# Value pages multiplied one by one, and loads of eight slots in a weight stream

## The chip, the cores and the metric

The kernel runs on all 8 cores of one Trainium2 chip. Each core computes 32 of the 256 prompt tokens and one of the 8 sample sequences, and each reads all weights itself, so that every core moves about 289 MB. The metric is the device time of the slowest core in microseconds (us). Cores 0 and 1, 2 and 3, and so on are called a pair of neighbours here.

## The reference

One decoder layer for a prompt of 256 tokens and eight samples of 8 tokens with 2048 cached positions each. After an RMSNorm one input projection makes nine column blocks. Two branches follow, then a merge, an output projection and a SwiGLU FFN:

```python
u = rms_norm(x, norm_mix_pre) @ w_in
hq, hf, hi, hgate, dq, dk, dv, g_hg, g_da = split(u)
o_hg = hgrn2_recurrence(hq, hf, hi, lb, s0)         # gated linear recurrence, chunked
s = q @ k_all.T * DA_DH**-0.5 + bias                # two softmax maps a head
p = softmax(s); pd = p[map 0] - lam * p[map 1]
o_da = pd @ v_all                                   # 2048 cached keys and values, and the new ones
mixed = (sigmoid(g_hg) * (o_hg' @ w_branch_hg) + sigmoid(g_da) * (o_da' @ w_branch_da)) @ w_out
x = x + rms_norm(mixed); h = rms_norm(x)
x = x + rms_norm((silu(gate) * up) @ w_ffn_down)    # gate, up = split(h @ w_ffn_up)
```

The outputs are x, the new keys and values, and the recurrence states. The cached keys and values lie in pages of 128 positions, 16 pages to a sample, found by a page table.

## The kernel before

All inputs of a core come as one ordered stream of 536 items of 0.5 MB (128 partitions of 4096 B): 504 weight granules ("w", named by set and number, as I0 3) and, woven in between, the 16 pages of cached keys ("k") and 16 of cached values ("v"). A ring of slots in SBUF takes them in the order of a fixed list (SLOT); the slots are shared by all kinds. Up to item 127 the ring has 12 slots, from 128 on 14, from 222 on 26 and from 260 on 32. A load is asked for when its slots are free, and in order: the weights by SyncE (SP), the pages by an indirect load of GpSimd (POOL). Whoever waits holds up all that is behind it on its queue.

In phase one (items 0 to 207: the input projection) each weight granule is split into a high part by ScalarE (w_hi) and a rest by VectorE (w_lo, event lo_ready), four buffers of each, and TensorE multiplies both. Sets K, F, V, I are multiplied with the weights as the stationary side (24 matmuls a granule), the others with the tokens as the stationary side. A weight's slot is free again when w_lo is made. In phase two (from item 208: branch projections, output, FFN) TensorE reads the granules directly, two matmuls each; a slot is free when they have run (event granule_used).

Between the granules each engine has other work at fixed places of the stream (`run_to` on TensorE, `split.upto` on the others). For this change matter: the scores of the key pages, multiplied one by one; the softmax, whose transposed weights p_T are complete at V1 6; the value pages; the transposes of the past keys of the recurrence (past_keys, copied by kept_keys); and the transposes of value tokens (turn_tokens). They share the PSUM banks 6 and 7. A page's slot is free when TensorE has multiplied it (page_used).

The value pages are multiplied in groups of four: value_page (L1182) does nothing for three pages, and at the fourth waits for all four and multiplies them into bank 7. VectorE then adds the bank to a sum in SBUF (`added`), and only after that bank 7 may be used again. There are four such groups, at items 147, 161, 179 and 195, and past_keys and the next group wait for the additions in turn.

In phase two one DMA loads four slots that lie side by side (2 MB, rows of 16384 B in DRAM and in each partition), or two for the pieces of the ring that have but two; phase one loads two (1 MB, rows of 8192 B).

Of the kernel before, what the change touches and what calls it, by code (L numbers as in the profile page):

```python
# [13 lines left out]
P = 128  # L14
# [8 lines left out]
PAGE, PAGES, POOL = 128, 16, 160  # L23
# [55 lines left out]
for _name in list(SETS)[list(SETS).index("da0"):]:  # L79
# [11 lines left out]
          PLACE["w", "hg1", 0] + RING + FEW + WIDE + 2 * BUFS + 2: LAST_PAIR + EXTRA}  # L91
FOURS_FROM, FOURS_TO = PLACE["w", "da0", 0], len(STREAM) - 4
SLOT, _order, _at = [], list(range(RING)), 0
# [46 lines left out]
def at(name, q):  # L140

    return NUMBER["w", name, q]
# [5 lines left out]
def build(nc, w_stream, xT, x_pair, ck, cv, st, pt, g_pre, g_rows, hgw, lbl, lamv, table, c_ident, c_hot, c_pair,  # L148
          c_pick_s, c_pick_p, c_map, c_part, c_past, c_causal, c_rows, y, k_T, v_T, h_p, h_s):
    with ExitStack() as ctx:  # L150
# [218 lines left out]

        o_at = [ps[:, 7, 0:DV], ps[:, 7, DV:2 * DV], o_sum[:, 0:DV], o_sum[:, DV:2 * DV]]  # L370

# [112 lines left out]
        def _(act):  # L484
# [136 lines left out]
            copy(pT_own[2][:, :], ps[0:TILE_C, 7, 256:512], "own_pTc")  # L621
            split.upto(at("V1", 1) + 3)
            act.wait_ge(sem("smp_max"), 1)
            act.activation(s_all[:, :], s_all[:, :], ACT.Exp, bias=small[:, 17:18], accum_out=small[:, 18:19]).then_inc(sem("smp_p"), 1)
# [13 lines left out]
            lo_rows("ghg1", 1, 4, [("gate_out", 1)])  # L638
            split.upto(at("I0", 1) + 3)
            tokens("v", v_tok, 1, "A")  # L640
            split.upto(at("I0", 2) + 3)
            tokens("v", v_tok, 1, "B")
            gate_sigmoid(2, 1, sg_hg)
            split.upto(at("I0", 3) + 3)
            tokens("v", v_tok, 1, "C")
            split.upto(at("I0", 6) + 3)
            act.wait_ge(sem("kv_stored"), 16)
            kept_keys(0)
# [3 lines left out]
            kept_keys(1)  # L652
            split.upto(at("I1", 3) + 3)
            act.wait_ge(sem("decays"), 2)
            tokens("i", i_tok, 0, "A")
            split.upto(at("I1", 4) + 3)
            tokens("i", i_tok, 0, "B")
            gate_sigmoid(3, 0, sg_da)
            split.upto(at("I1", 5) + 3)
            tokens("i", i_tok, 0, "C")  # L660
            split.upto(at("I1", 6) + 3)
            act.wait_ge(sem("o_own"), 1)
            act.wait_ge(sem("o_added"), 4)
            for n in range(4):
# [77 lines left out]
        def _(dve):  # L742
# [247 lines left out]

            split.upto(at("V1", 7) + 1)
            dve.wait_ge(sem("hgate_sig"), 1)
# [6 lines left out]
            add_rows(sg_hg[LO_AT:PACK, :], 1, 4, 5, "gate_out")  # L999
            split.upto(at("I0", 1) + 3)  # L1000
            added(0)
            split.upto(at("I0", 4) + 3)
            added(1)
            dve.wait_ge(sem("a_pe"), 1)
# [6 lines left out]
            add_rows(sg_da[0:ROWS, :], 0, 4, 6, "gate_out")  # L1011
            split.upto(at("I1", 1) + 3)
            added(2)
            split.upto(at("I1", 4) + 3)
            added(3)
            split.upto(at("I1", 6) + 3)
            dve.wait_ge(sem("o_own"), 1)
# [103 lines left out]
        def _(pe):  # L1121
# [60 lines left out]
            def value_page(c):  # L1182

                if c % 4 < 3:
                    return
                pages = range(c - 3, c + 1)
                slots = [has_landed(pe, ("v", "V", n)) for n in pages]
                for event, n in (((("smp_pTc", 2),), (("o_added", 1),), (("o_added", 2), ("past_kept", 2)), (("o_added", 3), ("past_kept", 4)))[c // 4]):
                    pe.wait_ge(sem(event), n)
                if c == PAGES - 1:  # L1190
                    pe.wait_ge(sem("new_pTc"), 1)
                    pe.wait_ge(sem("turn_kept"), turn("v1"))
                for g in range(2):
                    for n, slot in zip(pages, slots):
                        for j in range(4):
                            h = 4 * g + j
                            ins = pe.matmul(ps[32 * j:32 * j + 32, 7, g * DV:g * DV + DV], p_T[:, n, 32 * g:32 * g + 32],
                                            slot[:, h * DV:h * DV + DV], start=n % 4 == 0, stop=n % 4 == 3 and n < PAGES - 1)
                        if g:
                            ins.then_inc(page_used, 1)  # L1200
                    if c == PAGES - 1:
                        for j in range(4):
                            h = 4 * g + j
                            ins = pe.matmul(ps[32 * j:32 * j + 32, 7, g * DV:g * DV + DV], p_new[:, 32 * g:32 * g + 32],
                                            v_tok[0][:, h * DV:h * DV + DV], start=False, stop=True)
                if c < PAGES - 1:
                    pe.wait_ge(page_used, PAGES + c + 1)
                    pe.sem_inc(sem("o_part"), 1)
                else:
                    ins.then_inc(sem("o_part"), 1)  # L1210
# [129 lines left out]

            run_to("I0", 1)
            pe.wait_ge(sem("stage_set"), 2)
            pe.wait_ge(sem("new_pTc"), 1)
            turn_tokens("v", 1, "A")
            run_to("I0", 2)
            turn_tokens("v", 1, "B")
            run_to("I0", 3)
            turn_tokens("v", 1, "C")

            run_to("I0", 4)  # L1350
            pe.wait_ge(sem("turn_kept"), turn("v1"))
            pe.wait_ge(sem("decays"), 2)
            for h in range(HEADS):
# [4 lines left out]

            run_to("I0", 6)
            pe.wait_ge(sem("a_T"), 1)  # L1360
            pe.wait_ge(sem("o_added"), 2)
            past_keys(0)

            run_to("I1", 2)
            pe.wait_ge(sem("past_kept"), 2)
            pe.wait_ge(sem("o_added"), 3)
            past_keys(1)

            run_to("I1", 3)
            pe.wait_ge(sem("stage_set"), 3)  # L1370
            pe.wait_ge(sem("past_kept"), 4)
            turn_tokens("i", 0, "A")
            run_to("I1", 4)
            turn_tokens("i", 0, "B")
            run_to("I1", 5)
            turn_tokens("i", 0, "C")

            run_to("I1", 6)
            pe.wait_ge(sem("o_added"), 4)
            for g in range(2):  # L1380
                for n in range(3):
                    for j in range(4):
                        h = 4 * g + j
                        ins = pe.matmul(ps[32 * j:32 * j + 32, 7, g * DV:g * DV + DV], pT_own[n][:, 32 * h:32 * h + 32],
                                        v_tok[n][:, h * DV:h * DV + DV], start=n == 0, stop=n == 2)
# [238 lines left out]
```

## Time and profile before

| | |
|---|---|
| Time, median of 3 runs (lowest to highest) | 885.04 us (883.83 to 887.93) |
| The profiled execution | 886.12 us |
| Its span from first to last instruction, slowest core (7) | 884.2 us |
| Spans of the other cores | 874.8 to 882.6 us |
| DMA, mean over the span | 327 GB/s, 289.18 MB |
| Busy on core 7: PE, DVE, ACT, POOL | 718.0, 309.3, 256.9, 64.4 us |

The profile is of one execution, with stretches of time counted from the first instruction of a core. PE is TensorE, DVE VectorE, ACT ScalarE, POOL GpSimd, SP the queue that issues the weight loads. The DMA share is the mean busy share of a core's 16 DMA engines, the clock that of TensorE as granted (1.00 is 2.4 GHz). Phase one ends at about 380 us.

### The profile page before, as it was taken

The page shows a single profiled execution, that of the slowest core. Times are in us where ns is not written, and L with a number is a line of the kernel's source. Part 1 is how long each engine was busy: PE and PEld are TensorE (multiplying, and loading weights), DVE is VectorE, ACT ScalarE, POOL GpSimd, SP SyncE. Part 2 cuts the span into 40 slices and gives each one's busy share as a digit, 9 for nine tenths or more (in the row PEclk, how much of TensorE's full clock was granted, in tenths as well). Part 3 has the DMA queues.
Part 4 walks back from the last instruction along what each step waited for, and adds up shares of the span by engine and source line. Part 5 has one row for each costly group of instructions (what it writes and reads, how often), then busy time and mean ns, then how long its engine had stood idle before and what let it go on. Part 6 is the DMA issues. An engine that isn't in the chain of part 4 may idle for free.

```text
span 884.2 us, 10270 instructions; the slowest of 8 cores (874.8 to 884.2 us)
## 1 busy us (share of the span) xinstructions
PE 718.0 (81%) x4284; PEld 423.0 (48%) x4284; DVE 309.3 (35%) x405; ACT 256.9 (29%) x340; POOL 64.4 (7%) x77
## 2 busy tenths in 40 slices
PE   6798999899999989899398867767778666776576
PEld 6786888688888778663133212212222121222122
DVE  6866887688977465623102000000000000000001
ACT  6755567465776354730001100000000000000000
POOL 1240121220113120000000000000000000000000
PEclk9999999989999999999688989888888999889889
DMA  8999999999999795999999999999999999999995
GB/s 267 294 318 328 333 319 337 339 323 338 342 348 320 236 339 213 323 341 329 351 338 351 336 341 343 348 345 347 343 346 339 348 348 342 348 343 348 338 341 212
DMA packets 35158, 289.18 MB, mean 327 GB/s; under 512 B 5025, under 2 KB 5121, under 8 KB 12710
## 3 DMA queue, kind: packets, MB, share of 16 engines
q1 hardware_dynamic: 27992, 266.75, 88.5%
q0 software_dynamic: 7120, 21.77, 7.7%
q8 instruction: 34, 0.56, 0.2%
q14 instruction: 12, 0.10, 0.0%
HBM read 285.91 MB, written 2.57 MB: 326 GB/s over the span
## 4 chain that ended last, share of the span: by engine, by line
DMA 41%; PE 9%; issue 2%; DVE 0%; ACT 0%; POOL 0%; DVEq 0%; SPq 0%
DMA raw_near<-w_stream 39%; PE ps L1157 9%; DMA g_halves<-g_rows 2%; PE ps L1473 1%; ACT junk L513 0%; PE ps L1458 0%; DVE mixed L1091 0%; DVE x1w L1093 0%; DVE mixed L1117 0%; DVEq L150 0%; POOL x_rows L479 0%; DMA h_s<-s 0%; POOL to_rows L480 0%; PE ps L1450 0%; ACT small L706 0%
## 5 line engine op out<-in xcount | busy, mean ns | idle before, releaser
L745 DVE TENSOR_TENSOR w_lo<-raw_near,w_hi 128x1024 fp32r<-128x1024 f32 x168 | 199.7, 1221 | 78.5 <-ACT w_hi L490 77.9
L490 ACT ACTIVATE w_hi<-raw_near 128x1024 fp32r<-128x1024 f32 x168 | 169.9, 1051 | 118.4 <-DMA raw_near<-w_stream 59.1
L1142 PE MATMUL ps<-x_hi,w_hi 128*128 128x264 f32 x512 | 136.5, 300 | 23.4 <-ACT w_hi L490 17.3
L1142 PE MATMUL ps<-x_lo,w_hi 128*128 128x264 f32 x512 | 132.4, 292 | 0.0
L1142 PEld LDWEIGHTS ps<-x_hi,w_hi 128*128 128x128 f32 x512 | 100.6, 197 | 31.2 <-ACT w_hi L490 19.5
L1157 PE MATMUL ps<-raw_near,in_b 128*64 128x512 f32 x336 | 88.5, 672 | 26.5 <-DMA raw_near<-w_stream 26.4
L1142 PEld LDWEIGHTS ps<-x_lo,w_hi 128*128 128x128 f32 x512 | 100.9, 197 | 0.8
L1103 DVE SCALAR_TENSOR_TENSOR gu<-ps,small,sig 104x256 f32<-104x256 f32 x11 | 5.3, 484 | 254.0 <-ACT sig L728 254.0
L1147 PE MATMUL ps<-w_hi,pack_a 128*104 128x512 f32 x224 | 71.4, 400 | 5.3 <-ACT w_hi L490 5.1
L1142 PE MATMUL ps<-x_hi,w_lo 128*128 128x264 f32 x512 | 74.0, 288 | 0.0
L1147 PE MATMUL ps<-w_lo,pack_a 128*104 128x512 f32 x224 | 71.9, 402 | 2.5 <-DVE w_lo L745 2.5
L1157 PE MATMUL ps<-raw_split,in_b 128*64 128x512 f32 x208 | 55.1, 680 | 20.2 <-DMA raw_split<-w_stream 20.2
L1142 PEld LDWEIGHTS ps<-x_hi,w_lo 128*128 128x128 f32 x512 | 67.8, 192 | 0.2 <-DVE w_lo L745 0.2
L1157 PEld LDWEIGHTS ps<-raw_near,in_b 128*64 128x64 f32 x336 | 26.0, 153 | 80.1 <-issue 61.9
L728 ACT ACTIVATE sig<-ps,small 104x256 f32<-104x256 f32 x11 | 5.2, 474 | 170.0 <-PE ps L1157 170.0
L1157 PE MATMUL ps<-raw_near,hid 128*64 128x512 f32 x144 | 35.3, 640 | 14.8 <-DMA raw_near<-w_stream 14.8
L1147 PEld LDWEIGHTS ps<-w_lo,pack_a 128*104 128x104 f32 x224 | 37.4, 171 | 19.8 <-DVE w_lo L745 6.6
L1111 DVE TENSOR_TENSOR x1w<-ps,w_rows 104x512 f32<-104x512 f32 x2 | 1.4, 692 | 128.6 <-ACT junk L513 128.6
L1157 PEld LDWEIGHTS ps<-raw_split,in_b 128*64 128x64 f32 x208 | 16.9, 154 | 58.1 <-issue 44.3
L1147 PEld LDWEIGHTS ps<-w_hi,pack_a 128*104 128x104 f32 x224 | 34.9, 169 | 14.8 <-ACT w_hi L490 6.9
L513 ACT ACTIVATE junk<-ps 104x512 f32<-104x512 f32 x4 | 2.4, 596 | 129.7 <-PE ps L1157 129.7
L1157 PE MATMUL ps<-raw_wide,in_b 128*64 128x512 f32 x112 | 28.6, 658 | 12.7 <-DMA raw_wide<-w_stream 12.7
(302 smaller groups left out, 598.6 us busy)
## 6 DMA issues: line engine op xcount, KB each, us to landing
raw_near<-w_stream SPq DMA_DIRECT2D x80, 1024.0 KB, 13.0
raw_near<-w_stream SPq DMA_DIRECT2D x32, 2048.0 KB, 44.5
raw_split<-w_stream SPq DMA_DIRECT2D x20, 2048.0 KB, 45.0
raw_wide<-w_stream SPq DMA_DIRECT2D x10, 2048.0 KB, 44.6
raw_extra<-w_stream SPq DMA_DIRECT2D x9, 2048.0 KB, 43.1
raw_few<-w_stream SPq DMA_DIRECT2D x15, 1024.0 KB, 31.4
raw_last<-w_stream SPq DMA_DIRECT2D x9, 1024.0 KB, 41.3
raw_near<-w_stream SPq DMA_DIRECT2D x12, 512.0 KB, 17.1
```

The source lines that it names most:

```text
L490: act.activation(w_hi[n % BUFS][:, :], slot[:, :], ACT.Copy).then_inc(hi_ready, 1)
L513: return act.activation(dst, src, ACT.Square, accum_out=to)
L728: act.activation(sig[0:PACK, :], ps[0:PACK, ROW_BANK[f"up{s}"], 0:256], ACT.Sigmoid, scale=small2[0:PACK, 3:4]).then_inc(sem("up_sig"), 1)
L745: dve.tensor_tensor(w_lo[n % BUFS][:, :], raw[SLOT[PLACE[WEIGHTS[n]]]][:, :], w_hi[n % BUFS][:, :].bitcast(F32), ALU.subtract).then_inc(lo ...
L1103: chain(dve.scalar_tensor_tensor(gu[0:PACK, :], bank[:, 0:256], small2[0:PACK, 4:5], sig[0:PACK, :], ALU.mult, ALU.mult))
L1111: done(dve.tensor_tensor(x1w[0:PACK, cols], ps[0:PACK, ROW_BANK[name], :], w_rows[0:PACK, 2, cols], ALU.mult), "ffn_out")
L1142: mm = pe.matmul(ps[:, m, 0:T], w[:, c, m, :], x[:, 2 * q + c, :], start=first, stop=last)
L1147: mm = pe.matmul(ps[0:PACK, 4 + b, :], pack_a[:, q, :], w[:, 512 * b:512 * b + 512], start=q == 0 and w is hi_w, stop=q == SETS[name] - 1 ...
L1157: mm = pe.matmul(ps[LO_AT * b:LO_AT * b + WIDE_X, ROW_BANK[name], :], x[:, k0 + q, :], slot[:, 512 * b:512 * b + 512], start=q == 0, stop= ...
L1473: ins = pe.matmul(ps[0:PACK, GAIN_BANK[n] + b, :], to_rows[:, :], g_halves[:, n, 512 * b:512 * b + 512], start=True, stop=True)
```

## The change

Every value page is multiplied at its own place in the stream. Bank 7 collects pages 0 to 3 first, then pages 4 to 15 together with the new values: before page 0 and before page 4 (SUMMED) the bank is cleared by a product with zeros, and all pages are added to it. There are two sums instead of four, so VectorE adds twice. Since bank 7 is taken from page 4 on, past_keys moves ahead of it (to V1 1 and I0 0, before at I0 6 and I1 2), the copies of kept_keys with it, the product a_pe and the token transposes by one granule, and the own values' product (o_own) from bank 7 to 6. Pages 2 and 3 come four items earlier.

From item 226 on two pieces of the ring, slots 18 to 25 and 0 to 7, are loaded by one DMA each for eight slots (4 MB, rows of 32768 B); the order of the slots is turned so that slots 0 to 7 follow each other, and the weights in DRAM are laid out to match. The last loads are as they were.

```diff
-PAGES_AFTER = {"F0": (7,), "F1": (1, 3, 5, 7), "V0": (1, 3, 5), "V1": (5, 7), ...}
+PAGES_AFTER = {"F0": (7,), "F1": (1, 3, 5, 7), "V0": (1, 3, 5), "V1": (5, 6), ...}
...
+    if _i == SPLIT_STAGE:
+        _order[WIDE + 2 * BUFS:] = [RING, RING + 1] + list(range(8, RING)) + list(range(8))
...
+SIZES = {RING: 2, RING + FEW + WIDE: 8, RING + FEW + WIDE + 2 * BUFS: 2, 0: 8}
 while _i < FOURS_TO:
-    _near = RING <= SLOT[_i] < RING + FEW or SLOT[_i] - (RING + FEW + WIDE + 2 * BUFS) in range(LAST_PAIR)
-    _size = 2 if _near else 4
+    _size = SIZES.get(SLOT[_i], 4)
+    if _i < SPLIT_STAGE or _i > len(STREAM) - 24:
+        _size = min(_size, 4)
...
             def value_page(c):
 
-                if c % 4 < 3:
-                    return
-                pages = range(c - 3, c + 1)
-                slots = [has_landed(pe, ("v", "V", n)) for n in pages]
...
+                slot = has_landed(pe, ("v", "V", c))
+                if c == 0:
+                    pe.wait_ge(sem("smp_pTc"), 2)
+                elif c == SUMMED:
+                    pe.wait_ge(sem("o_added"), 1)
+                    pe.wait_ge(sem("past_kept"), 4)
+                if c in (0, SUMMED):
+                    for j in range(4):
+                        pe.matmul(ps[32 * j:32 * j + 32, 7, 0:2 * DV], ident[:, 32 * j:32 * j + 32],
+                                  nothing[:, 0:1].broadcast_to([P, 2 * DV]), start=True, stop=False)
+                for g in range(2):
+                    for j in range(4):
+                        h = 4 * g + j
+                        ins = pe.matmul(ps[32 * j:32 * j + 32, 7, g * DV:g * DV + DV], p_T[:, c, 32 * g:32 * g + 32],
+                                        slot[:, h * DV:h * DV + DV], start=False, stop=c == SUMMED - 1 and g == 1)
+                ins.then_inc(page_used, 1)
...
+            run_to("V1", 1)
+            pe.wait_ge(sem("own_pTc"), 1)
+            pe.wait_ge(sem("decays"), 1)
+            past_keys(0)
+
             run_to("V1", 2)
-            pe.wait_ge(sem("own_pTc"), 1)
+            pe.wait_ge(sem("past_kept"), 2)
...
-            run_to("I0", 1)
+            run_to("I0", 0)
+            pe.wait_ge(sem("decays"), 2)
+            pe.wait_ge(sem("new_pTc"), 1)
+            pe.wait_ge(sem("o_added"), 1)
+            past_keys(1)
```

On TensorE, from the last row granules of V1 to the first of I0 (L1147 and L1145 are a row granule, L1142 and L1140 one of V or I; pick_sr makes the new tokens' softmax weights, s_all holds p_T, raw_near and raw_few are ring slots). Before:

```order
L1339 MATMUL ps<-pick_sr,s_all 40x64
...
L1142 MATMUL ps<-x_hi,w_lo 128x264 x8
L1147 MATMUL ps<-w_hi,pack_a 104x512 x2
...
L1197 MATMUL ps<-raw_near,s_all 32x128 x32
...
L1248 MATMUL ps<-ident,stage 40x128 x4
```

And in the changed kernel:

```order
L1190 MATMUL ps<-nothing,ident 32x256 x4
L1195 MATMUL ps<-raw_near,s_all 32x128 x16
L1343 MATMUL ps<-pick_sr,s_all 40x64
...
L1195 MATMUL ps<-raw_few,s_all 32x128 x16
L1145 MATMUL ps<-w_hi,pack_a 104x512 x2
...
L1253 MATMUL ps<-ident,f_T 128x128 x4
L1253 MATMUL ps<-ident,f_T 96x128 x4
```

The four pages that ran as one block of 32 matmuls after the last granule of ghg1 run as two pairs, the first with the clear ahead of it before V1 6, the second after ghg1 12; the past keys' transposes (f_T) follow before I0 0.

On ScalarE at V1 1 and V1 2 (bias_p holds the own softmax weights, kd the past keys' transposes, the row of 2088 columns is the exponential of the sample's scores). Before:

```order
L501 ACTIVATE bias_p<-ps 96x256
L490 ACTIVATE w_hi<-raw_near 128x1024
L624 ACT_TABLE_LOAD
L624 ACTIVATE s_all,small<-s_all,small 128x2088
L490 ACTIVATE w_hi<-raw_near 128x1024 x3
```

And in the changed kernel:

```order
L507 ACTIVATE bias_p<-ps 96x256
L496 ACTIVATE w_hi<-raw_near 128x1024
L507 ACTIVATE kd<-ps 128x512
L507 ACTIVATE kd<-ps 96x512
L631 ACT_TABLE_LOAD
L631 ACTIVATE s_all,small<-s_all,small 128x2088
L496 ACTIVATE w_hi<-raw_near 128x1024 x3
```

Two copies have come in ahead of the exponential and the high parts of the three granules behind it.

On SP, the loads of one round in phase two, from the wide slots on (128x4096 is a load of four slots, 128x8192 of eight; raw_split are slots 18 to 25, raw_near slots 0 to 11). Before:

```order
L406 DMA raw_wide<-w_stream 128x4096
L406 DMA raw_split<-w_stream 128x4096 x2
L406 DMA raw_near<-w_stream 128x4096
L406 DMA raw_few<-w_stream 128x2048
L406 DMA raw_near<-w_stream 128x4096 x2
```

And in the changed kernel:

```order
L412 DMA raw_wide<-w_stream 128x4096
L412 DMA raw_split<-w_stream 128x8192
L412 DMA raw_few<-w_stream 128x2048
L412 DMA raw_near<-w_stream 128x4096
L412 DMA raw_near<-w_stream 128x8192
```

Slots 4 to 7, which were refilled ahead of the two raw_few slots, now follow at the end with slots 0 to 3 in one load.

## Rows read from the trace of the kernel before

**Rows 1.** Busy us by engine in a stretch, core 7; columns in its first line.

```profile
core 7: us, PE busy (x) PEld busy (x) DVE busy (x) ACT busy (x) POOL busy (x), PEclk, DMA share, GB/s
490.00:870.00 380.00, 272.12 (x1032) 83.11 (x1028) 10.65 (x23) 13.05 (x28) 0.00 (x0) 0.88 1.00 346
```

**Rows 2.** DMA issues: tiles, queue, count, KB, median us to landing; second: 376 to 378.

```profile
raw_near<-w_stream SPq DMA_DIRECT2D x32, 2048.0 KB, 44.5
...
raw_near<-w_stream SPq DMA_DIRECT2D x1, 2048.0 KB, 15.8
...
raw_near<-cv,page_at POOLq DMA_INDIRECT x12, 12.0
```

**Rows 3.** Busy us by engine, two stretches, of cores 2, 3, 6, 7 in turn.

```profile
100.00:280.00 180.00, 174.35 (x1443) 149.86 (x1442) 145.23 (x177) 117.62 (x132) 33.66 (x28) 0.99 1.00 337
280.00:360.00 80.00, 76.31 (x712) 63.58 (x712) 51.28 (x46) 47.12 (x58) 9.70 (x9) 1.00 0.92 316
...
100.00:280.00 180.00, 173.54 (x1435) 149.71 (x1434) 145.25 (x178) 114.40 (x129) 32.12 (x27) 0.98 0.98 329
280.00:360.00 80.00, 74.52 (x659) 62.38 (x658) 47.63 (x43) 44.05 (x49) 10.32 (x9) 0.98 0.86 293
...
100.00:280.00 180.00, 172.76 (x1443) 148.25 (x1443) 144.24 (x178) 117.22 (x132) 34.48 (x28) 1.00 0.99 334
280.00:360.00 80.00, 76.67 (x714) 63.78 (x714) 51.86 (x47) 47.47 (x58) 9.71 (x8) 1.00 0.91 322
...
100.00:280.00 180.00, 174.59 (x1438) 150.69 (x1437) 145.53 (x178) 115.06 (x130) 32.26 (x27) 0.98 0.99 333
280.00:360.00 80.00, 71.58 (x635) 59.86 (x634) 44.74 (x41) 40.68 (x45) 10.54 (x9) 0.96 0.82 275
```

**Rows 4.** Busy us by engine, slices of 10 us, core 7.

```profile
290.00:300.00 10.00, 9.82 (x133) 8.25 (x132) 3.79 (x5) 3.08 (x4) 2.34 (x2) 1.00 0.56 177
...
340.00:350.00 10.00, 10.00 (x123) 7.91 (x121) 6.02 (x6) 5.36 (x6) 0.00 (x0) 1.00 0.29 119
```

**Rows 5.** Waits of SP's queue, core 7: waiter, releaser, us in total, times, longest.

```profile
SPq L326 <- PE ps L1197: 44.3, 3, 21.4
```

**Rows 6.** Timeline of core 7: start, us, instruction, [idle before <- releaser].

```profile
233.77 0.59 ACT L501 ACTIVATE v_tokA<-ps 40x512 f32<-40x512 f32 x1
...
290.37 1.96 PE L1197 MATMUL ps<-raw_near,s_all 128*32 128x128 f32 x64
...
325.28 1.07 POOL L470 DMA_INDIRECT raw_few<-cv,page_at  x1 [30.19 <-PE ps L1197]
...
389.49 0.33 SPq L406 DMA_DIRECT2D raw_near<-w_stream  x1
...
400.56 6.63 SPq L406 DMA_DIRECT2D raw_near<-w_stream  x2
```

**Rows 7.** Waits of TensorE, core 7, 225 to 380 us: us in total, times, longest.

```profile
PE ps L1147 <- ACT w_hi L490: 4.0, 3, 2.5
PE ps L1142 <- ACT w_hi L490: 2.8, 3, 1.5
```

**Rows 8.** DMA queues (packets, MB, share of 16 engines): 200 to 270, last 490 to 870.

```profile
q1 hardware_dynamic: 2804, 20.42, 85.7%
q0 software_dynamic: 912, 3.23, 13.2%
...
q1 hardware_dynamic: 10379, 131.21, 99.6%
```

**Rows 9.** Spans and granted clock of cores.

```profile
core 2: 876.2 us, clock 0.922
core 3: 881.7 us, clock 0.932
...
core 6: 874.8 us, clock 0.941
core 7: 884.2 us, clock 0.922
```

More of the change, by code:

```diff
@@ L42 @@
 NEAR = PAGE + NQ
+SUMMED = 4
 CONSTS = 11 * 16
@@ L92 @@
 FOURS_FROM, FOURS_TO = PLACE["w", "da0", 0], len(STREAM) - 4
+SPLIT_STAGE = SPLIT + len(PAGE_ITEMS) + RING + FEW
 SLOT, _order, _at = [], list(range(RING)), 0
@@ L368, in build @@
         HALVES = {"out0": "m_in", "up0": "h2_in"}
-        o_at = [ps[:, 7, 0:DV], ps[:, 7, DV:2 * DV], o_sum[:, 0:DV], o_sum[:, DV:2 * DV]]
+        o_at = [ps[:, 6, 0:DV], ps[:, 6, DV:2 * DV], o_sum[:, 0:DV], o_sum[:, DV:2 * DV]]
         def halves_view(bank, n):
@@ L622, in _ @@
             split.upto(at("V1", 1) + 3)
+            kept_keys(0)
             act.wait_ge(sem("smp_max"), 1)
@@ L638, in _ @@
             lo_rows("ghg1", 1, 4, [("gate_out", 1)])
-            split.upto(at("I0", 1) + 3)
+            kept_keys(1)
+            split.upto(at("I0", 2) + 3)
             tokens("v", v_tok, 1, "A")
-            split.upto(at("I0", 2) + 3)
+            split.upto(at("I0", 3) + 3)
             tokens("v", v_tok, 1, "B")
             gate_sigmoid(2, 1, sg_hg)
-            split.upto(at("I0", 3) + 3)
+            split.upto(at("I0", 4) + 3)
             tokens("v", v_tok, 1, "C")
-            split.upto(at("I0", 6) + 3)
-            act.wait_ge(sem("kv_stored"), 16)
-            kept_keys(0)
             split.upto(end_of("gda0") + 3)
@@ L989, in added @@
                     done(dve.tensor_copy(o_sum[:, :], ps[:, 7, 0:2 * DV]), "o_added")
-            split.upto(at("V1", 7) + 1)
+            split.upto(at("V1", 7) + 2)
+            added(0)
             dve.wait_ge(sem("hgate_sig"), 1)
@@ L999, in _ @@
             add_rows(sg_hg[LO_AT:PACK, :], 1, 4, 5, "gate_out")
[L1000 to L1003, printed above, removed]
+            split.upto(at("I0", 5) + 3)
             dve.wait_ge(sem("a_pe"), 1)
@@ L1011, in _ @@
             add_rows(sg_da[0:ROWS, :], 0, 4, 6, "gate_out")
-            split.upto(at("I1", 1) + 3)
-            added(2)
             split.upto(at("I1", 4) + 3)
-            added(3)
-            split.upto(at("I1", 6) + 3)
+            added(1)
+            split.upto(at("I1", 5) + 3)
             dve.wait_ge(sem("o_own"), 1)
@@ L1182, in value_page @@
             def value_page(c):
-                if c % 4 < 3:
-                    return
-                pages = range(c - 3, c + 1)
-                slots = [has_landed(pe, ("v", "V", n)) for n in pages]
-                for event, n in (((("smp_pTc", 2),), (("o_added", 1),), (("o_added", 2), ("past_kept", 2)), (("o_added", 3), ("past_kept", 4)))[c // 4]):
-                    pe.wait_ge(sem(event), n)
-                if c == PAGES - 1:
+                slot = has_landed(pe, ("v", "V", c))
[14 more added lines that the diff above has]
+                ins.then_inc(page_used, 1)
+                if c == SUMMED - 1:
+                    pe.wait_ge(page_used, PAGES + c + 1)
+                    pe.sem_inc(sem("o_part"), 1)
+                elif c == PAGES - 1:
                     pe.wait_ge(sem("new_pTc"), 1)
                     pe.wait_ge(sem("turn_kept"), turn("v1"))
[L1193 to L1201, printed above, removed]
+                    for g in range(2):
                         for j in range(4):
@@ L1357, in _ @@
             done(ins, "a_pe")
-            run_to("I0", 6)
+            run_to("I1", 2)
+            pe.wait_ge(sem("stage_set"), 3)
             pe.wait_ge(sem("a_T"), 1)
[L1361 to L1367, printed above, removed]
+            turn_tokens("i", 0, "A")
             run_to("I1", 3)
-            pe.wait_ge(sem("stage_set"), 3)
-            pe.wait_ge(sem("past_kept"), 4)
-            turn_tokens("i", 0, "A")
+            turn_tokens("i", 0, "B")
             run_to("I1", 4)
-            turn_tokens("i", 0, "B")
+            turn_tokens("i", 0, "C")
             run_to("I1", 5)
-            turn_tokens("i", 0, "C")
-            run_to("I1", 6)
-            pe.wait_ge(sem("o_added"), 4)
+            pe.wait_ge(sem("turn_kept"), turn("i0"))
             for g in range(2):
@@ L1383, in _ @@
                         h = 4 * g + j
-                        ins = pe.matmul(ps[32 * j:32 * j + 32, 7, g * DV:g * DV + DV], pT_own[n][:, 32 * h:32 * h + 32],
+                        ins = pe.matmul(ps[32 * j:32 * j + 32, 6, g * DV:g * DV + DV], pT_own[n][:, 32 * h:32 * h + 32],
                                         v_tok[n][:, h * DV:h * DV + DV], start=n == 0, stop=n == 2)
```

29 lines of the change are left out of this document (11 added, 18 removed).

## The prediction

> **What bounds the kernel now.** I read first the stretches of time by engine with the share and the rate of the DMA. From 490 to 870 us core 7 has its DMA engines busy all the time (share 1.00, 346 GB/s), with TensorE's matmuls busy for 272 of 380 us [rows 1]. A load of 2 MB lands there 44.5 us after its issue [rows 2], so that some 44.5 x 346 = 15.4 MB are always asked for, nearly the whole ring of 16.8 MB. Phase two thus waits for bytes alone, and since the weights come as one ordered stream, the end moves only where a byte was late: by time in which the engines moved nothing, or by a changed rate.
>
> The same view for the stretch before shows where they moved nothing. Between 100 and 280 us the two cores of a neighbouring pair together move 337 + 329 = 666 GB/s (cores 2 and 3) and 334 + 333 = 667 (cores 6 and 7), at shares of 0.98 to 1.00; between 280 and 360 us only 316 + 293 = 609 and 322 + 275 = 597, at shares of 0.82 to 0.92 [rows 3]. In slices of 10 us core 7 has two holes: a share of 0.56 from 290 to 300 us and of 0.29 from 340 to 350 us [rows 4]. TensorE is busy for 9.82 and 10.00 us of these same slices, so it isn't idle then: the loads are held up by places in the ring.
>
> Who holds them the waits of the DMA queue tell: three waits of SP on line 1197, the value pages' matmuls, 44.3 us in total, and POOL's own page load waits 30.19 us for the same line [rows 5, 6]. A weight's slot is free once VectorE has made its low part (lo_ready), some items ahead of TensorE; a value page's slot only when the matmuls of its group of four have run, and the group runs where its fourth page stands in the stream. Page 4 (item 152) therefore sits in the ring until item 161, and the weights of items 166 and 167, which take the slots of pages 4 and 5, hold up every load of SP behind them. TensorE pays afterwards, when it catches up with loads issued too late: 4.0 and 2.8 us of waiting for w_hi, which waits for the loads [rows 7].
>
> **The change, part by part.** *Pages one by one.* Each page is now multiplied where it stands, and its slot is free up to 11 items earlier (page 4 after item 152 instead of 161, page 12 after 184 instead of 195). With the 14 slots of this stage the load that takes its place is asked for about as early as it is between 100 and 280 us, where the sixteen key pages are multiplied singly in the same way. So I price the stretch from 280 to 360 us at the pace from 100 to 280 us. Pair 2 and 3: 80 x (1 - 609/666) = 6.8 us; pair 6 and 7: 80 x (1 - 597/667) = 8.4 us. I count by pairs because a neighbour takes what the other leaves: while core 7 makes 275 GB/s in this stretch, core 6 makes 322 with holes of its own.
>
> That is the upper bound. The lower one is TensorE, which is nearly full itself: its matmuls are busy for 76.31 us (core 2) and 74.52 us (core 3) of these 80 us, so it can give back at most 3.7 and 5.5 us, 4.6 us on the mean of the pair [rows 3]. Part of that busy time is stretched, since cores 3 and 7 were granted a clock of 0.98 and 0.96 there, against 1.00 on cores 2 and 6; without holes that goes too.
>
> *What is added.* Two clears of bank 7 by a product with zeros, four matmuls of 256 columns each: as many columns as one page's eight of 128, and four pages took 1.96 us [rows 6], so 0.5 us each, 1.0 us on TensorE. Their bounds are 0 (beside a wait) and 1.0 us each (the weights are loaded anew for wider matmuls). *What is moved.* The key transposes for the past state go from I0 6 and I1 2 to V1 1 and I0 0, because bank 7 is taken from page 4 on. TensorE's share is unchanged; ScalarE's two copies each time now stand ahead of the big exponential and of the next w_hi. One such copy takes 0.59 us [rows 6]. Between nothing and 1.2 us twice, I take 0.6 us in total, since ScalarE is busy for only 114 to 118 of the 180 us ahead [rows 3]. What gets late next: the exponential, and behind it on ScalarE the three w_hi of V1 2, for which TensorE waits. TensorE's own waits for the matmuls of a finished page group go from three to one; I leave that as reserve. Sum of this part for pair 2 and 3, which gains least: 6.8 - 1.0 - 0.6 = 5.2 by the bytes, 4.6 by TensorE; I take 5.0, nearer to the former because of the stretched time.
>
> *Eight slots by one load.* From item 226 on, 19 loads of 4 MB (79.7 MB, 230 us at 346 GB/s) replace 38 of 2 MB. Two things can follow. First, the loads are issued later, since eight slots must be free. At its thinnest the queue is short before the wide slots open: the load issued at 377 us lands after 15.8 us [rows 2], which is 5.4 MB with its own 2.1 MB; then 6.3 MB are added at once (222 to 233). The 2 MB that used to follow at 389 us now wait for items 218 to 221, until about 407 us. In between 3.1 MB are issued, and 30 us x 0.346 = 10.4 MB are moved; 5.4 + 6.3 + 3.1 - 10.4 leaves 4.4 MB or 13 us of work [rows 6]. So nothing runs dry: 0 us. If that cover were gone, the price would be at most those 2 MB, 6 us, once. Second, the rate may change with rows of 32 KB. No row shows such a row. From rows of mostly 8 KB (200 to 270 us) to rows of mostly 16 KB, the hardware queue's bytes by its share of 16 engines go from 20.42 MB / (0.857 x 70 us x 16) = 21.27 to 131.21 / (0.996 x 380 x 16) = 21.67 GB/s for one engine, 1.9% more [rows 8]. Another 1.9% on 230 us is 4.4 us less; as much more is the other bound. I take 0: the sum over a pair is the limit that shows, not the row, since core 6 makes 322 GB/s at a share of 0.91 from 280 to 360 us, which is 354 while its engines work, with rows of 8 KB and a neighbour short of work [rows 3].
>
> **Sum.** The spans are 876.2 and 881.7 us on cores 2 and 3, 874.8 and 884.2 on cores 6 and 7 [rows 9]; pairs 0, 1 and 4, 5 lie between. Pair 2 and 3: mean 878.95 - 5.0 = 873.95. Of their difference of 5.5 us the stretch makes 80 x 316/337 = 75.0 (5.0 lost) against 80 x 293/329 = 71.2 (8.8 lost), 3.8 us; 1.7 stays, half of it on the slower core: 874.8. Pair 6 and 7: 879.5 - (8.4 - 1.6) = 872.7 and about 1 for the difference, 873.7. The slowest core sets the time: 874.8, with the 1.9 us by which the profiled execution (886.12) exceeds its span (884.2) 876.7, and less the 1.1 us by which that execution exceeds the median of 885.04: 875.6, rounded to 876 us, 1.0% faster. Its own range is 872 to 880.
>
> **The rivals.** *The pages take the wait over (about 885 us).* A page that takes an earlier page's slot (4 and 5 after 0 and 1, 12 and 13 after 8 and 9) can be asked for only when that page was multiplied. POOL needs some 2 us, the landing 12.0 us [rows 2, 6]; 14 stream items later, at 0.524 MB / 334 GB/s = 1.57 us each or 22 us, TensorE wants it. That leaves 8 us. If the queue is fuller without holes and landing takes 25 us, TensorE stands 5 us at either place, 10 us in all, and the gain is gone: 885.6. For it: TensorE now waits on each page, with all weights queued behind. Against it: the key pages do the same between 100 and 280 us, at shares of 0.98 to 1.00.
>
> *Long rows lift the rate (871 us).* The 1.9% of [rows 8] once more: 876 - 4.4 = 871.6. For it: that step. Against it: in that stretch 13.2% of the engines' time also went to the pages and small transfers of the other queue, which may be all of the difference. The Trainium skill (HBM Reference, Specifications (TRN2)) gives each core, with its neighbour streaming, about 358 GB/s; by that ceiling the 230 us could lose 230 x (1 - 346/358) = 7.7 us, to 868; the trace agrees in so far as 346 lies below it.
>
> *Long rows lower the rate (over 889.5 us).* Sixteen engines each fetch eight rows at a distance of 32 KB instead of 16 KB; if that costs rate, every per cent costs 2.3 us. It decides the sign from 14 us or 6% on; at 7% it is 892. Against it: the last doubling did not cost any.
>
> **Chances.** Forecast 0.57, pages late 0.17, rate up 0.18, rate down 0.08. About 0.5% (4.4 us) is what a measurement of this kernel can tell from no change: faster 0.75 (forecast and rate up), same 0.17, slower 0.08. The range of 869 to 885 us reaches from a rate a little over that of the second rival to the late pages; left out are the loss of rate and the outer halves of the other two.
>
> **What would show it.** Right: in the stretch from 280 to 360 us a DMA share of 0.97 or more on every core, no wait of SP on the value pages' line over 5 us, the last granule of I1 on TensorE 5 to 12 us earlier on the slow cores, and 490 to 860 us at 346 GB/s as before. Wrong, by the pages: TensorE idle just ahead of a page's first matmul. Wrong, by the rate: another GB/s at a DMA share of 1.00 in phase two. Wrong, by the eight slots: a share under 0.97 between 390 and 460 us.

## The result, and the profile after

The changed kernel takes 875.51 us (median of 9 runs; 886.72 for the kernel before in the 10 runs beside them): a ratio of 0.988 (95% interval 0.985 to 0.990), 11 us or 1.2% faster. 876 was forecast. The profiled execution took 875.74 us. One of the nine runs, at 907.01 us with a lower granted clock on cores 4 to 7, and the runs like it of the other kernels enter no ratio. Spans of the cores shown in [rows 9]:

```profile
core 2: 863.9 us, clock 0.913
core 3: 869.2 us, clock 0.913
...
core 6: 872.2 us, clock 0.911
core 7: 873.9 us, clock 0.909
```

The same stretches as in [rows 3, 4], with the same columns, of the changed kernel: cores 2, 3, 6 and 7 from 280 to 360 us, then slices of core 7.

```profile
280.00:360.00 80.00, 79.68 (x717) 67.68 (x716) 54.38 (x53) 49.73 (x60) 9.54 (x8) 1.00 0.99 340
...
280.00:360.00 80.00, 79.15 (x740) 66.14 (x739) 53.72 (x53) 50.99 (x61) 10.47 (x9) 1.00 1.00 336
...
280.00:360.00 80.00, 79.68 (x748) 67.35 (x747) 54.69 (x54) 50.77 (x61) 10.48 (x9) 1.00 1.00 338
...
280.00:360.00 80.00, 79.65 (x743) 66.36 (x742) 54.09 (x53) 51.06 (x61) 10.70 (x9) 1.00 1.00 337
...
290.00:300.00 10.00, 10.00 (x94) 8.24 (x93) 5.74 (x6) 7.01 (x9) 2.61 (x2) 1.00 0.99 343
340.00:350.00 10.00, 9.99 (x113) 7.18 (x115) 7.08 (x8) 7.08 (x8) 0.00 (x0) 1.00 1.01 337
...
450.00:460.00 10.00, 10.00 (x44) 3.28 (x42) 0.00 (x0) 0.44 (x1) 0.00 (x0) 0.88 0.76 270
```

The holes are gone: the share is 0.99 to 1.00 on all four cores (0.82 to 0.92 before), the pairs move 676 and 675 GB/s (609 and 597 before), and core 7's slices have 0.99 and 1.01 where they had 0.56 and 0.29. The last line is a hole that the kernel before did not have, and core 7 shows it most: in the same slice the other cores have shares of 0.78 to 1.02. In the kernel before, core 7's row reads:

```profile
450.00:460.00 10.00, 10.00 (x52) 3.34 (x50) 0.00 (x0) 0.44 (x1) 0.00 (x0) 1.00 1.01 339
```

The waits of SP's queue of the changed kernel, core 7, which answer to [rows 5] (waiter, releaser, us in total, times, longest; L1195 is the value pages' product):

```profile
SPq L332 <- PE ps L1195: 24.3, 5, 5.6
SPq L324 <- DMA h_s<-s: 18.6, 1, 18.6
```

The longest wait for a value page has fallen from 21.4 to 5.6 us, and 5.6 is the longest on all eight cores. TensorE's waits between 225 and 366 us, which answer to [rows 7], are all of this:

```profile
PE ps L1145 <- DVE w_lo L747: 0.3, 1, 0.3
PE ps L1140 <- ACT w_hi L496: 0.3, 1, 0.3
PE ps L1145 <- ACT w_hi L496: 0.2, 1, 0.2
```

None is for a page, nor is any on the other seven cores. The second wait of SP is for the store of the recurrence states, h_s. Before, it was:

```profile
SPq L318 <- DMA h_s<-s: 6.9, 1, 6.9
```

What stands around that store the timeline shows (start, us, instruction, [idle before <- releaser]; core 7). The kernel before:

```profile
408.23 0.57 POOL L475 DMA_DIRECT2D h_p<-s_in  x1 [76.61 <-DVE s L1049]
...
424.99 0.58 POOL L479 DMA_DIRECT2D x_rows<-x_pair  x1 [15.67 <-issue]
...
441.10 3.70 PE L1473 MATMUL ps<-g_halves,to_rows 2*104 2x512 f32 x4 [6.95 <-DMA g_halves<-g_rows]
```

And the changed one:

```profile
395.65 0.57 POOL L481 DMA_DIRECT2D h_p<-s_in  x1 [73.78 <-DVE s L1047]
...
424.11 0.58 POOL L485 DMA_DIRECT2D x_rows<-x_pair  x1 [27.38 <-issue]
...
426.55 0.95 PE L1449 MATMUL ps<-ident,sg_hg 104*128 104x104 f32 x4 [20.37 <-DVE sg_hg L1073]
...
443.27 3.71 PE L1472 MATMUL ps<-g_halves,to_rows 2*104 2x512 f32 x4 [10.01 <-DMA g_halves<-g_rows]
```

The states are stored 12.6 us earlier. But POOL may ask for x_rows and the gains (g_halves), and VectorE may go on to the merge, only when the stores have landed, since the memory is used again; and that took 27.4 instead of 15.6 us. So x_rows is asked for at the same time as before, TensorE stands still for 20.37 us, and the product with the gains comes 2 us later than before though phase one ended 12 us earlier on this core. No slot is freed meanwhile, and from 450 to 460 us a quarter of the DMA's time is empty.

### The profile page after: what moved, and what is told of

Its sections match the earlier page's. It is cut to its first block, busy times and chain, and to the rows that moved or that the text cites. A ratio compares the mean times of both kernels' runs of the same rounds, so it can differ in the third digit from the quotient of the medians.

```text
span 873.9 us, 10266 instructions; the slowest of 8 cores (863.9 to 873.9 us)
## 1 busy us (share of the span) xinstructions
PE 700.7 (80%) x4300; PEld 419.8 (48%) x4300; DVE 308.5 (35%) x403; ACT 257.8 (29%) x340; POOL 65.4 (7%) x77
## 4 chain that ended last, share of the span: by engine, by line
DMA 36%; PE 13%; issue 3%; DVE 0%; ACT 0%; POOL 0%; DVEq 0%; SPq 0%
DMA raw_near<-w_stream 34%; PE ps L1155 12%; DMA g_halves<-g_rows 2%; PE ps L1472 1%; ACT junk L519 0%; PE ps L1442 0%; PE ps L1457 0%; DVE mixed L1089 0%; DVE x1w L1091 0%; DVE mixed L1115 0%; DVEq L156 0%; POOL x_rows L485 0%; DMA h_s<-s 0%; POOL to_rows L486 0%; PE ps L1449 0%
## 5 line engine op out<-in xcount | busy, mean ns | idle before, releaser
L747 DVE TENSOR_TENSOR w_lo<-raw_near,w_hi 128x1024 fp32r<-128x1024 f32 x170 | 202.1, 1221 | 75.4 <-ACT w_hi L496 74.8
L496 ACT ACTIVATE w_hi<-raw_near 128x1024 fp32r<-128x1024 f32 x170 | 172.4, 1052 | 110.7 <-PE ps L1140 62.9
L1140 PE MATMUL ps<-x_hi,w_hi 128*128 128x264 f32 x512 | 134.9, 298 | 18.9 <-ACT w_hi L496 14.0
L1140 PE MATMUL ps<-x_lo,w_hi 128*128 128x264 f32 x512 | 131.2, 290 | 0.0
L1155 PE MATMUL ps<-raw_near,in_b 128*64 128x512 f32 x336 | 91.4, 693 | 44.0 <-DMA raw_near<-w_stream 44.0
L1140 PEld LDWEIGHTS ps<-x_hi,w_hi 128*128 128x128 f32 x512 | 99.3, 194 | 25.5 <-ACT w_hi L496 14.9
L1140 PEld LDWEIGHTS ps<-x_lo,w_hi 128*128 128x128 f32 x512 | 99.6, 195 | 1.0
L1155 PE MATMUL ps<-raw_split,in_b 128*64 128x512 f32 x208 | 57.5, 714 | 28.2 <-DMA raw_split<-w_stream 28.2
L1140 PE MATMUL ps<-x_hi,w_lo 128*128 128x264 f32 x512 | 73.6, 287 | 0.0
L1145 PE MATMUL ps<-w_lo,pack_a 128*104 128x512 f32 x224 | 70.7, 396 | 2.9 <-DVE w_lo L747 2.9
L1145 PE MATMUL ps<-w_hi,pack_a 128*104 128x512 f32 x224 | 70.7, 396 | 0.2 <-ACT w_hi L496 0.2
L1140 PEld LDWEIGHTS ps<-x_hi,w_lo 128*128 128x128 f32 x512 | 67.5, 191 | 0.2 <-DVE w_lo L747 0.2
L1145 PEld LDWEIGHTS ps<-w_lo,pack_a 128*104 128x104 f32 x224 | 36.8, 168 | 20.0 <-DVE w_lo L747 7.2
L1145 PEld LDWEIGHTS ps<-w_hi,pack_a 128*104 128x104 f32 x224 | 34.7, 168 | 8.6 <-issue 1.0
L1155 PEld LDWEIGHTS ps<-raw_near,hid 128*64 128x64 f32 x144 | 12.4, 152 | 49.5 <-issue 49.5
```

What stands on the lines that cost most here:

```text
L496: act.activation(w_hi[n % BUFS][:, :], slot[:, :], ACT.Copy).then_inc(hi_ready, 1)
L747: dve.tensor_tensor(w_lo[n % BUFS][:, :], raw[SLOT[PLACE[WEIGHTS[n]]]][:, :], w_hi[n % BUFS][:, :].bitcast(F32), ALU.subtract).then_inc(lo ...
L1140: mm = pe.matmul(ps[:, m, 0:T], w[:, c, m, :], x[:, 2 * q + c, :], start=first, stop=last)
L1145: mm = pe.matmul(ps[0:PACK, 4 + b, :], pack_a[:, q, :], w[:, 512 * b:512 * b + 512], start=q == 0 and w is hi_w, stop=q == SETS[name] - 1 ...
L1155: mm = pe.matmul(ps[LO_AT * b:LO_AT * b + WIDE_X, ROW_BANK[name], :], x[:, k0 + q, :], slot[:, 512 * b:512 * b + 512], start=q == 0, stop= ...
```

## Experiments

Theory A: the holes of phase one are the whole gain, and the loads of eight slots only cost something, through the state stores. Theory B: the long rows also lift the rate. Theory C: the loads of eight slots do nothing. The runs came in three lots, each lot on one chip, with its own runs of the kernel before. All ratios are to these.

| | lot 1 | lot 2 | lot 3 |
|---|---|---|---|
| changed kernel | | 0.9872 (0.9849 to 0.9896) | 0.9897 (0.9879 to 0.9915) |
| pages alone | 0.9911 (0.9886 to 0.9936) | 0.9898 (0.9876 to 0.9919) | |
| eight slots alone | 0.9978 (0.9964 to 0.9992) | | |
| eight slots late | 0.9886 (0.9862 to 0.9910) | 0.9868 (0.9840 to 0.9897) | |
| rows of 8 KB | 0.9912 (0.9895 to 0.9929) | | |
| stores in 2 KB pieces | | 0.9885 (0.9861 to 0.9909) | |
| order alone | | | 0.9896 (0.9878 to 0.9914) |
| short rows early | | | 0.9909 (0.9891 to 0.9927) |
| short loads last | | | 0.9884 (0.9863 to 0.9906) |

**Pages alone**, twice: the changed kernel without the turned order and with four slots a load, as before.

```diff
-    if _i == SPLIT_STAGE:
-        _order[WIDE + 2 * BUFS:] = [RING, RING + 1] + list(range(8, RING)) + list(range(8))
...
-    _size = SIZES.get(SLOT[_i], 4)
+    _near = RING <= SLOT[_i] < RING + FEW or SLOT[_i] - (RING + FEW + WIDE + 2 * BUFS) in range(LAST_PAIR)
+    _size = 2 if _near else 4
```

> The value pages singly, with the loads of phase two as before (four slots, 2 MB, old order of slots). Theory A (the holes of phase one were the whole gain; the long rows only slow the two state stores beside them, and the time lost behind these opened the hole at 450 to 460 us): 872 to 875 us, ratio 0.984 to 0.988, h_s landing 15 to 17 us after its issue, DMA share of 0.97 or more from 450 to 460 us on cores 3 and 7, x_rows asked for before 415 us. Theory B (the long rows lift the rate and give part of the gain): 878 to 881 us. Theory C (the loads of eight slots neither cost nor give anything): 875 to 876 us and the same hole at 450 to 460 us.

> The pages alone once more. Theory A: ratio 0.984 to 0.988. Theory B: 0.990 to 0.993, a mean of the cores of 343 to 344 GB/s from 490 to 840 us where the changed kernel has 345 to 346.

Measured: 0.9911 and 0.9898, a gain of 8.2 and 9.2 us. The stretch from 280 to 360 us is full, and so is the one behind the stores (core 7):

```profile
280.00:360.00 80.00, 79.68 (x716) 67.69 (x716) 53.32 (x52) 50.97 (x61) 10.20 (x9) 1.00 1.00 335
450.00:460.00 10.00, 10.00 (x44) 3.10 (x42) 0.69 (x1) 1.60 (x3) 0.00 (x0) 1.00 1.01 351
```

So the change of the value pages, which closes the holes of phase one, makes most of the gain: 9.2 of 12.0 us in lot 2, where both kernels ran. The new hole comes with the loads of eight slots. Which part of the page change does it (single pages, pages 2 and 3 four items earlier, the moved transposes) was not taken apart. Theory A had the pages alone faster than the changed kernel; they are slower, by 2.7 us in lot 2 (876.43 against 873.69 us, ranges apart). Theory A falls: the loads of eight slots and their order do not only cost something.

**Eight slots alone**: the kernel before, with only the order and the sizes of the change.

> The loads of eight slots alone, with the value pages in groups of four as before. Theory A: 886 to 890 us, ratio 1.000 to 1.005, never under 0.998; the holes between 280 and 360 us as before, h_s landing 25 to 28 us after its issue, 344 to 347 GB/s from 490 to 860 us. Theory B: 879 to 882 us, with over 349 GB/s there. Theory C: 886 us, h_s landing after 16 us.

Measured: 0.9978, a gain of 2 us, against theory A (never under 0.998, and 886 us or more) by a hair, and well short of B. Theory C has the time (886 us; 886.38 measured) but not the store of the states, which lands after 26 us as A had it. The rate from 490 to 840 us, mean of the eight cores' rows, is 343.8 GB/s, and 343.5 with the pages alone on the same chip: no step in the rate that could be 2 us (0.1% of 350 us is 0.3 us).

**Eight slots late**, twice: no load of eight slots before item 284, so none beside the stores.

```diff
-    if _i < SPLIT_STAGE or _i > len(STREAM) - 24:
+    if _i < PLACE["w", "up0", 8] or _i > len(STREAM) - 24:
```

> The changed kernel, but with the loads of eight slots only from item 284 on (up0 12), so that none is under way while the states are stored and x_rows and the gains are loaded. Theory A: h_s lands after 15 to 17 us, x_rows is asked for 10 us earlier, no slice of 10 us from 400 to 490 us under a DMA share of 0.94, and 872 to 874.5 us, 1 to 3 us faster than the changed kernel. Theory B: slower than the changed kernel by the part of the 79.7 MB that now comes with short rows, 876 to 877 us. Theory C: 875 to 876 us.

> The loads of eight slots from item 284 on, once more. Theory A: as the pages alone, ratio 0.984 to 0.988. Theory B with a hole that costs: 2 to 3 us faster than the changed kernel, ratio 0.984 to 0.987, since 0.86 MB on the mean of the cores that the changed kernel lacks from 400 to 490 us are moved. If the hole is given back behind it: within 1 us of the changed kernel.

Measured: 0.9886 and 0.9868; in lot 2, 0.9868 against 0.9872 of the changed kernel, no difference. Its slice on core 7 (lot 1) is full:

```profile
450.00:460.00 10.00, 10.00 (x44) 3.16 (x42) 0.69 (x1) 1.60 (x3) 0.00 (x0) 1.00 1.01 344
```

h_s lands after 20 us, x_rows is asked for some 6 us earlier than in the changed kernel (10 were expected), and the end is the same. So the hole costs nothing that these runs can measure, which is to within some 2 us. By the means of the eight cores in lot 2, the changed kernel moves 0.63 MB less than this one from 400 to 490 us (333.6 against 340.6 GB/s), and 0.13 MB more from 360 to 400 us and 0.31 MB more from 490 to 840 us (346.8 against 343.6, 345.2 against 344.4). So 0.13 MB are moved ahead of the hole and 0.31 MB come back behind it; this is read from one profile each, and by what mechanism it comes back is open.

**Rows of 8 KB**: all loads of phase two for two slots.

```diff
+    _size = min(_size, 2)
```

> The changed kernel with all loads of phase two for two slots (1 MB, rows of 8192 B). Theory A: 16 packets of the two state stores for each DMA engine take turns with packets of 8 KB, so h_s lands after 8 to 11 us; if row length does not matter for the rate, 342 to 347 GB/s from 490 to 860 us and 872 to 876 us. Theory B (rate goes with row length, 1.9% for each doubling): 333 GB/s there and 885 to 890 us, with h_s landing as in the changed kernel.

Measured: 0.9912, some 2 us slower than eight slots late beside it, and as fast as the pages alone (880.24 and 880.00 us). Core 3 from 490 to 840 us, in the kernel before, the changed one and this one in turn (columns of [rows 1]):

```profile
490.00:840.00 350.00, 244.57 (x954) 75.57 (x953) 10.64 (x23) 13.05 (x28) 0.00 (x0) 0.91 1.00 344
```

```profile
490.00:840.00 350.00, 247.06 (x984) 78.56 (x982) 10.64 (x23) 13.05 (x28) 0.00 (x0) 0.85 1.00 346
```

```profile
490.00:840.00 350.00, 222.25 (x920) 59.43 (x918) 9.74 (x21) 10.27 (x25) 0.00 (x0) 1.00 1.00 340
```

All at a share of 1.00. On one chip the means of the cores are 340.2 GB/s with rows of 8 KB, 343.5 with mostly 16 KB and 343.8 to 343.9 with the long rows: the step from 8 to 16 KB is worth 1.0%, the one to 32 KB 0.1%. That lies between the theories, of which A named 342 to 347 GB/s and B 333. In lots 2 and 3 the changed kernel is 0.3% above the run without long rows (345.2 against 344.2; 343.6 against 342.5), but the other kernels with long rows in these lots lie anywhere from 0.0 to 0.4% above it (344.4 and 345.5; 342.4 and 342.8). So the step to 32 KB is worth 0 to 0.4%, or 0 to 1.3 us of the 2 to 3, and that it is worth anything is not shown. In this run all loads at the end are in pairs too, so its end may have given back part of what its rate cost (see short loads last).

The state store shows how rows and small transfers go together. Its landing on core 7 (tiles, queue, count, KB, median us from issue to landing), in the changed kernel, with the pages alone, and here:

```profile
h_s<-s POOLq DMA_DIRECT2D x1, 512.0 KB, 27.4
```

```profile
h_s<-s POOLq DMA_DIRECT2D x1, 512.0 KB, 19.3
```

```profile
h_s<-s POOLq DMA_DIRECT2D x1, 512.0 KB, 12.5
```

The longer the rows of the loads beside it, the later the store lands, on the cores read (0, 3 and 7 of each run) 12.5 to 15.0, 17.4 to 20.7 and 25 to 27 us. (For rows of 8 KB, theory A had named 8 to 11.) The kernel before, with rows of 16 KB, has 15.4 to 17.0 us on its eight cores; eight slots alone, which differs from it in nothing but the loads, has 26.0 to 26.6. The Trainium skill (DMA: Bandwidth & Descriptors, Queues, rings and completion order) says that each DMA engine takes turns between its queues, one packet from each. The trace agrees in kind: the two stores have rows of 4096 B, 256 in all or 16 for each engine; a row of 8, 16 or 32 KB takes an engine 0.38, 0.76 or 1.51 us at the 21.7 GB/s of [rows 8], so 16 turns with one row each are, by estimate, 6, 12 or 24 us. The measured step from 8 to 16 KB is some 5 us, near the 6; the one to 32 KB is some 7 us (10 from the kernel before to eight slots alone) instead of 12, perhaps because loads with shorter rows stood between.

**Stores in 2 KB pieces**: each state store in two halves, to double the packets that wait for turns.

```diff
-            pool.dma_start(h_p, s_in[:, :, :]).then_inc(sem("states_stored"), 16)
...
+            for half in (slice(0, 4), slice(4, 8)):
+                pool.dma_start(h_p[:, half, :], s_in[:, half, :]).then_inc(sem("states_stored"), 16)
...
-        MIXER_LEFT = (("o_in", 2), ("states_stored", 32), ("kv_stored", 48))
+        MIXER_LEFT = (("o_in", 2), ("states_stored", 64), ("kv_stored", 48))
```

> The changed kernel with the two state stores cut into halves of four heads: the same 1 MB in 256 more packets, of 2048 B instead of 4096 B. Theory of turns (each packet of a store waits for a packet of the load queue on its DMA engine, and with rows of 32 KB that packet is long): the last store lands 42 to 54 us after its issue instead of 26, x_rows is asked for after 437 us, a hole of 12 to 20 us of the DMA between 450 and 480 us, 886 to 896 us. Theory of bytes (the stores take the time of their bytes beside the loads): 25 to 28 us and the time of the changed kernel.

Measured: x_rows is asked for 29 us after the first store was issued on core 3, against 27 us in the changed kernel; the time is the changed kernel's within the noise (0.9885 beside 0.9872). By its wording that is the theory of bytes. But POOL's queue from 380 to 470 us (packets, MB, share), here and in the changed kernel, both core 3, reads

```profile
q0 software_dynamic: 512, 1.50, 4.5%
```

```profile
q0 software_dynamic: 480, 1.50, 5.2%
```

The records have 32 more packets, not 256. The number of turns was not doubled, so the run does not reach the theory of turns; it stays as far shown as the three row lengths show it.

**The changed kernel, order alone, short rows early, short loads last.** Four runs of lot 3; the changed kernel ran in lot 2 as well. In order alone no load is over four slots. Short rows early has two slots a load from item 222 to 279, and eight from 284. Short loads last takes items 516 to 531 two by two.

```diff
-SIZES = {RING: 2, RING + FEW + WIDE: 8, RING + FEW + WIDE + 2 * BUFS: 2, 0: 8}
+SIZES = {RING: 2, RING + FEW + WIDE: 4, RING + FEW + WIDE + 2 * BUFS: 2, 0: 4}
```

> The changed kernel once more, unaltered, beside the pages alone and the late loads of eight slots on the same chip. Theory A (holes of phase one are the whole gain; the long rows cost the hole behind the state stores): ratio 0.986 to 0.990, 1 to 3 us slower than the pages alone. Theory B (the long rows also lift the rate, by more than the hole costs): 2 to 5 us faster than the pages alone, and over 0.4% more GB/s from 490 to 840 us on the mean of the cores. In the other lot of runs, on a chip that need not be the same, the pages alone had a ratio of 0.991 and the changed kernel 0.988.

> The changed kernel, unaltered, as the measure for the three runs beside it. Every theory: ratio 0.985 to 0.990.

> The changed kernel with the turned order of the slots but loads of four slots throughout, so that no row is longer than 16 KB. Theory of rows (the rows of 32 KB give the 2 to 3 us that the changed kernel is ahead of the pages alone): as the pages alone, ratio 0.989 to 0.992, 2 to 3 us slower than the changed kernel. Theory of order (the turned order gives them, by the last loads of the stream, whose pieces stand otherwise): as the changed kernel, within 1 us.

> The changed kernel with rows of 8 KB for the items 222 to 279 (loads of two slots), of 16 KB from 280, and eight slots from 284 on. If the time behind the state stores counts: h_s lands 12 to 15 us after its issue, x_rows is asked for before 411 us, no slice under 0.97 from 400 to 490 us, and 1 to 2 us faster than the changed kernel. If the hole at 450 to 460 us is given back behind it: the changed kernel within 1 us, or up to 1 us slower by the lower rate of the short rows.

> The changed kernel with the items 516 to 531 loaded two by two. If the end of the span waits for TensorE, which gets the last four slots of a load at once and is a few granules behind the last byte: 1 us faster on the mean of the cores (ratio lower by 0.001). If the end waits for the last byte alone: no change.

The changed kernel in lot 2 was 2.7 us ahead of the pages alone, as theory B had it, but with 0.3% more GB/s where B asked for over 0.4%. Order alone: 0.9896 beside 0.9897, so the turned order without any long row is as fast as the changed kernel, within about 2 us. But those 2 us are as much as was to be told apart: 0.9896 also lies in the range of the theory of rows (0.989 to 0.992), on the mean of the eight spans order alone gains 7.4 us against 8.5, and the pages alone did not run in this lot. Short rows early: h_s lands after 14 to 15 us, no slice is empty, and the time is not better (0.9909, 1.8 us behind the changed kernel, intervals overlapping): here too no cost of the hole shows.

Where the order can act shows in the chain of waits, in the last product of the stream (start, us, what). With the pages alone (core 1, lot 2), the changed kernel (core 3, lot 2) and short loads last (core 0):

```profile
859.30 8.76 PE ps L1151 x32
```

```profile
857.03 7.10 PE ps L1155 x32
```

```profile
861.70 1.10 PE ps L1157 x4
```

The last 32 matmuls start when the last load of four slots has landed, and the last four single loads are in by the time they are reached. They take 7.10 us at full clock and over 8 us otherwise. These are the slices around them, pages alone, then the changed kernel:

```profile
860.00:865.00 5.00, 5.00 (x20) 1.69 (x18) 0.00 (x0) 0.00 (x0) 0.00 (x0) 0.73 0.18 69
```

```profile
858.00:863.00 5.00, 5.00 (x26) 1.95 (x24) 0.00 (x0) 0.00 (x0) 0.00 (x0) 1.00 0.33 131
```

With the old order 7.10 us are seen on 2 of 8 cores (kernel before) and on 0 and 1 of 8 (pages alone); with the turned order on 3, 5 and 4 of 8 (changed kernel), 7 of 8 (order alone), 7 of 8 (eight slots alone), 5 and 3 (eight slots late) and 6 (short rows early), but on only 2 with stores in 2 KB pieces. The old order loads items 522 to 525, 526 and 527, then 528 to 531; the turned one 522 and 523, then 524 to 527. The last loads are thus not what they were, though the section on the change says so. TensorE has waited 3.82 us before the last 32 matmuls in the first case shown, 2.34 in the second. The wait alone does not decide: with the old order one core waited 3.77 us and took 7.10, with the turned one another waited 2.06 and took 8.80. The difference is 1.7 us on most cores concerned and 1.2 us on the mean of the eight in lot 2 (8.95 against 7.70), and no part of what the forecast had weighed. With the last loads in pairs only four matmuls are left on every core; the ratio is 0.9884 beside 0.9897. A gain of 1 us is likely and not shown by the times, whose intervals overlap. Its ratio is the lowest of that lot.

## Why the prediction was right, and which steps were not

**The holes (5.0 and 6.8 us on the pairs, 9.4 us on the slowest core).** Right in place, cause and size on the slowest core: the pages alone gave 8.2 and 9.2 us. On the mean of the eight spans they gave 7.5 and 8.0 us (lots 1 and 2), more than the two terms. The pace was taken from 100 to 280 us (666 and 667 GB/s) and came out at 676 and 675: 80 x (1 - 609/676) = 7.9 and 80 x (1 - 597/675) = 9.2 us. TensorE's bound of 4.6 us, towards which the first term was drawn, was none: on cores 2 and 3 the last granule of I1 starts 5.8 and 8.6 us earlier, and the pages alone took 7.1 and 6.8 us off the mean of that pair's spans. A likely reason, not tested by itself, is that a byte moved earlier counts although TensorE is full, since the ring takes it. On core 7 that start moved by 12.5 us, just beyond the 12 named, from

```profile
374.89 0.39 PE L1142 MATMUL ps<-x_hi,w_hi 128*128 128x264 f32 x1 [0.54 <-ACT w_hi L490]
```

to

```profile
362.42 0.28 PE L1140 MATMUL ps<-x_hi,w_hi 128*128 128x264 f32 x1
```

**What was added and moved.** Groups of the changed kernel, core 7, 225 to 300 us (busy us, mean ns of one):

```profile
L507 ACT ACTIVATE kd<-ps 128x512 f32<-128x512 f32 (+1 forms) x4 | 2.2, 592 | 2.0 <-PE ps L1253 2.0
...
L1190 PE MATMUL ps<-nothing,ident 128*32 128x256 f32 x16 | 1.3, 392 | 0.0
```

The two clears are busy for 1.3 us, 1.0 were taken; a copy takes 592 ns, 0.59 were taken. That they hide behind full buffers shows in TensorE's waits, 0.8 us in all.

**The rivals.** Pages late is refuted: TensorE waits for no page. (SP's longest wait for one, 5.6 us, is just over the 5 named.) Long rows lift the rate: by 0 to 0.4% instead of 1.9%, which these profiles do not tell from nothing. The Trainium skill (HBM Reference, Specifications (TRN2)) puts the ceiling of a core with a busy neighbour at about 358 GB/s; the traces stayed below it, with eight-core means of 342 to 346 from 490 to 840 us whether the rows had 16 or up to 32 KB, so that the distance to it was no gain to be had by longer rows. Long rows lower the rate is refuted: core 7 has 345 GB/s from 490 to 860 us, 344 before.

**Eight slots: "So nothing runs dry: 0 us".** This step failed. The bytes left in the queue were counted with everything else held at its times before, and the thinnest place sought at 407 us. But the state stores share the DMA engines with the long rows, take 12 us longer to land, and hold up VectorE, TensorE and the freeing of slots; the queue ran dry 50 us on, at 457 us. The check named for it (a share under 0.97 between 390 and 460 us) shows it: 0.76. The price, 24% of 10 us or 2.4 us on core 7 against the 6 us named, did not reach the end so far as the runs can tell, as two experiments without the hole are no faster. And the 2 to 3 us that order and long rows together gave were not in the sum: the end of the stream had not been looked at. That the total came within 0.5 us of the median is thus partly chance: the forecast of 9.4 us off the slowest core stood on the pages alone, which gave 8.2 and 9.2; 2 to 3 us more (2.7 in lot 2, 1.8 for eight slots alone in lot 1) came from what had been priced at nothing; and the forecast had started from 885.04 us, where the longer row of runs of the kernel before gives 886.72. How the 2 to 3 us divide between the rate (0 to 1.3 us) and the end (some 1.7 us on a core) the runs don't settle.

## What to carry to other kernels

Where a stream of loads is the bound, price a hole by its bytes on both cores of a pair, at the pace of the best stretch; here a TensorE that was busy for 74.5 to 76.3 of 80 us did not cap that gain. When the rows of a load grow, look for small transfers on another queue that something waits for. And read the last product of the chain: what is left to do when the last big load lands ends the chain, here 7.10 to 8.80 us on most cores.

## What was not expected of the hardware

The second of two stores of 0.5 MB landed after 12.5 to 15.0, 15.4 to 20.7 or 25 to 27 us beside loads with rows of 8, 16 or 32 KB, with the DMA engines full in each case. And with the same work and the same stream of bytes TensorE's granted clock from 490 to 840 us was 1.00 with loads of 1 MB, 0.91 in the kernel before and 0.85 with loads of up to 4 MB (rows above, core 3): 1.00 is the upper level, 2.4 GHz, and the others are means of stretches at that level and at the lower one, 1.2 GHz. What differs ahead of it is how TensorE waits (us in total, times, longest), here the changed kernel and then the loads of 1 MB, both core 3:

```profile
PE ps L1155 <- DMA raw_near<-w_stream: 64.6, 13, 8.7
```

```profile
PE ps L1156 <- DMA raw_near<-w_stream: 46.5, 42, 1.8
```

With many waits of at most 1.8 us for this tile the upper level held, with few of up to 8.7 us it did not; the kernel before lies between, with 19 waits of up to 4.4 us. That the length of the waits is the reason was not tested. The higher clock gave back nothing in this stretch, where the DMA share was 1.00.
